# Turning the cross output and the residual by halves, with low parts and copies in a new order

## What was changed

For the attention output, the first half is turned before the last head's products, then the first chunk of xo0 runs, and then the second half is turned. For the residual, the first half is turned before the last two chunks of xo1 instead of the last one, and the second half after the first chunk of g0. The first chunk's low part is made on VectorE instead of GpSimd. Low parts and rounded copies of other chunks change places with their neighbours on VectorE and ScalarE.

```diff
@@ -171,7 +171,7 @@
     n_chunks = len(chunks)
     n_ctx = tiles["ctx"][1]
 
-    on_pool = [n == P and c < tiles[f"xbc{XBC_ORDER[2]}"][0] or n != P and c % 3 == 0 and c < tiles[f"xbc{XBC_ORDER[0]}"][0] for c, (_, _, _, _, n) in enumerate(chunks)]
+    on_pool = [n == P and c < tiles[f"xbc{XBC_ORDER[2]}"][0] or n != P and c and c % 3 == 0 and c < tiles[f"xbc{XBC_ORDER[0]}"][0] for c, (_, _, _, _, n) in enumerate(chunks)]
     lo_count = [sum(x == on_pool[c] for x in on_pool[:c + 1]) for c in range(n_chunks)]
 
     ctx = ExitStack()
@@ -1134,6 +1134,9 @@
                 turn_row(ps[:, 2 + half, :], tmp[:, 1, half * 512:(half + 1) * 512], 4).then_inc(c_t, 1)
             read_out(pe, "mem2a", "mem2b", "mem3a", "mem3b")
             for h in range(XH):
+                if h == XH - 1:
+                    pe.wait_ge(c_fin, 2)
+                    stationary(6, o_tok, (0,))
                 if h % 2 == 0:
                     pe.wait_ge(c_cp, h // 2 + 1)
                 for m in range(MT):
@@ -1141,18 +1144,22 @@
                               xv[:, m, h * XD:(h + 1) * XD], start=(m == 0), stop=(m == MT - 1))
                 if h % 2:
                     last.then_inc(c_pv, 1)
-            for half in range(2):
-                pe.wait_ge(c_fin, half + 2)
-                stationary(6, o_tok, (half,))
-            gemm("xo0", **from_set(6))
+            gemm("xo0", only=0, **from_set(6))
+            pe.wait_ge(c_fin, 3)
+            stationary(6, o_tok, (1,))
+            for i in range(1, tiles["xo0"][1]):
+                gemm("xo0", only=i, **from_set(6))
             for i in range(tiles["xo1"][1]):
-                if i == tiles["xo1"][1] - 1:
+                if i == tiles["xo1"][1] - 2:
 
                     pe.wait_ge(r_add, 3)
                     stationary(7, xres, (0,))
                 gemm("xo1", only=i, **from_set(6))
+            gemm("g0", only=0, **from_set(7))
             pe.wait_ge(r_add, 4)
             stationary(7, xres, (1,))
+            for i in range(1, tiles["g0"][1]):
+                gemm("g0", only=i, **from_set(7))
 
 
             def turn_hidden(c):
@@ -1178,7 +1185,6 @@
                         last = mm(dst, hT_L[:, k, :], w, start=False, stop=(k == FT - 1))
                     last.then_inc(w_used, 1)
 
-            gemm("g0", **from_set(7))
             gemm("u0", **from_set(7))
             for c in range(1, FFC):
                 gemm(f"g{c}", **from_set(7))
@@ -1459,8 +1465,8 @@
                     gate(0)
             act.wait_ge(b_fin, 1)
             act.activation(sm_(BSNK, HEADS), sm_(BSNK, HEADS), ACT.Exp).then_inc(b_fin, 1)
+            gate(1)
             round_past("gate1")
-            gate(1)
 
             def rounded_set(s, halves=(0, 1)):
                 for half in halves:
@@ -1540,9 +1546,8 @@
                 act.activation(g_a, g_a, ACT.Sigmoid).then_inc(g_sig, 1)
                 round_past("dsa0", max(1 - i, 0))
             round_past("dsa0")
-            round_past("dsa1", 2)
+            round_past("dsa1")
             nc.scalar.preload_act_table_set("natural_log_exp_and_others")
-            round_past("dsa1")
 
             def keys_out(i):
                 done(act, f"mem{i}")
@@ -1589,7 +1594,7 @@
                 act.activation(xv[:, m, 0:512], bank_of(f"mem2{'ab'[m]}"), ACT.Copy, scale=sm_(MRS + m)).then_inc(free[m], 1)
 
             for i in range(2):
-                round_past(f"xq{i}", i)
+                round_past(f"xq{i}", 2 * i)
                 done(act, f"xq{i}")
                 if i == 0:
                     act.wait_ge(r_rs, 4)
@@ -1609,8 +1614,9 @@
                 act.activation(pT[:, 0, half * 512:(half + 1) * 512], ps[:, 2 + half, :], ACT.Copy).then_inc(c_cp, 1)
             rounded_set(6)
             round_past("xo0")
+            round_past("xo1", 2)
+            rounded_set(7, (0,))
             round_past("xo1", 1)
-            rounded_set(7, (0,))
             rounded_set(7, (1,))
             round_past("xo1")
             round_past("g0", 3)
@@ -1690,6 +1696,8 @@
             dve.wait_ge(s_pcol, 2)
             for i in range(NB):
                 gained(i)
+                if i == 0:
+                    rest_chunks(1)
                 if i < 2:
                     rest(i)
                 if i < NB - 1:
@@ -1906,9 +1914,12 @@
             for u in range(PAIRS):
                 b_max(u)
                 if u == 0:
+                    rest_past("gate3", 1)
+                    memory_gain(1)
+                if u == 1:
                     rest_past("gate3")
-                    memory_gain(1)
-                rest_chunks(c_sliding + u + AHEAD)
+                if u:
+                    rest_chunks(c_sliding + u + AHEAD)
 
             dve.wait_ge(tk_val, 8)
             dve.tensor_scalar(sc[:, :], sc[:, :], -NEG, NEG, ALU.mult, ALU.add).then_inc(masked, 1)
@@ -2037,12 +2048,13 @@
             dve.wait_ge(d_skip, 1)
             dve.wait_ge(st_tr, 4)
             dve.tensor_tensor(y_tok[:, :], skip, q_tok[:, :], ALU.add).then_inc(d_fin, 1)
+            rest_past("dsa0")
 
             dve.wait_ge(g_sig, 2)
             read_out(dve, "swa0", "swa1")
             dve.tensor_tensor(merged[:, :], merged[:, :], gates[:, D:2 * D], ALU.mult).then_inc(g_swa, 1)
             dve.wait_ge(g_swa, 1)
-            rest_past("dsa0")
+            rest_past("dsa1", 2)
             merge(0, "dsa", 0, 0)
             rest_past("dsa1", 1)
             dve.wait_ge(d_y, 4)
@@ -2112,9 +2124,11 @@
                 a, h2 = slice(half * 512, (half + 1) * 512), half * (XH // 2)
                 dve.wait_ge(c_cpq, half + 1)
                 dve.tensor_tensor(tmp[:, 1, a], q_tok[:, a], q_tok[:, a], ALU.mult).then_inc(c_q, 1)
+                if half == 0:
+                    rest_past("xq1", 2)
                 dve.wait_ge(c_q, 2 * half + 1)
                 dve.tensor_reduce(sm_(CSS + h2, XH // 2), by(tmp[:, 1, a], XH // 2), AXX, ALU.add).then_inc(c_q, 1)
-                rest_past("xq1", 2 - 2 * half)
+            rest_past("xq1")
             dve.wait_ge(c_q, 6)
             dve.tensor_tensor(by(q_tok[:, :], XH), by(q_tok[:, :], XH), wide(sm_(CSS, XH), [P, XH, XD]), ALU.mult).then_inc(c_q, 1)
             rest_past("mem3", 2)
@@ -2140,13 +2154,14 @@
                 dve.wait_ge(c_pv, half + 1)
                 dve.tensor_tensor(by(o_tok[:, half * 512:(half + 1) * 512], 2), by(ps[:, 6 + half, :], 2),
                                   wide(sm_(CREC + 2 * half, 2), [P, 2, XD]), ALU.mult).then_inc(c_fin, 1)
-            rest_set(6)
+                rest_set(6, (half,))
             rest_past("xo0")
             residual(1, "xo", 0)
+            rest_past("xo1", 2)
+            gained_set(7, (0,))
             rest_past("xo1", 1)
-            gained_set(7, (0,))
+            rest_set(7, (0,))
             residual(1, "xo", 1)
-            rest_set(7, (0,))
             gained_set(7, (1,))
             rest_set(7, (1,))
             rest_past("xo1")
```

## The program it belongs to

```python
def memory_cross_attention(u, m, wq, wkv, q_norm, k_norm, wo):
    q = _rms((u @ wq).reshape(b, s, XA_HEADS, XA_HEAD_DIM), q_norm)
    kv = (m @ wkv).reshape(b, m.shape[1], 2, XA_HEADS, XA_HEAD_DIM)
    k = _rms(kv[:, :, 0], k_norm)
    v = kv[:, :, 1]
    logits = jnp.einsum('bshd,bmhd->bhsm', q, k).astype(jnp.float32) * XA_HEAD_DIM ** -0.5
    p = jax.nn.softmax(logits, axis=-1).astype(v.dtype)
    o = jnp.einsum('bhsm,bmhd->bshd', p, v).reshape(b, s, XA_HEADS * XA_HEAD_DIM)
    return o @ wo

def swiglu_ffn(u, w_gate_up, w_down):
    gu = u @ w_gate_up
    return (jax.nn.silu(gu[..., :D_FF]) * gu[..., D_FF:]) @ w_down

# in reference():
    merged = g[:, :, 0] * y_dsa + g[:, :, 1] * y_swa + g[:, :, 2] * y_ssm
    x = x + merged @ w_out[i]
    x = x + memory_cross_attention(_rms(x, norm_xa[i]), _rms(mem, norm_mem[i]), ...)
    x = x + swiglu_ffn(_rms(x, norm_ffn[i]), ffn_w_gate_up[i], ffn_w_down[i])
```

## Baseline

| what | value |
|---|---|
| time, median of 3 runs | 612.02 us (611.93 to 613.49) |
| time of the profiled execution | 614.57 us |
| its span (slowest core, others from 608.6) | 612.7 us |
| TensorE (PE) busy | 593.1 us, 97% |
| VectorE (DVE) busy | 456.2 us, 74% |
| ScalarE (ACT) busy | 413.6 us, 68% |
| GpSimd (POOL) busy | 66.3 us, 11% |
| DMA moved | 112.42 MB, mean 183 GB/s |

### One profiled run, no edit

One profiled execution on the slowest core, in us unless ns is written; L12 is line 12 of the kernel. 1 busy time (PEld: TensorE's weight loads), 2 busy tenths in 40 slices (PEclk: granted clock), 3 DMA queues, 4 the chain that ended last, 5 costly groups with the idle time before them and its releaser, 6 DMA issues.

```text
span 612.7 us, 8423 instructions; the slowest of 8 cores (608.6 to 612.7 us)
## 1 busy us (share of the span) xinstructions
PE 593.1 (97%) x3167; PEld 501.1 (82%) x3167; DVE 456.2 (74%) x531; ACT 413.6 (68%) x589; POOL 66.3 (11%) x168
## 2 busy tenths in 40 slices
PE   7999999999999999999999999989999999999997
PEld 7998987888888888788789889867868777788886
DVE  4686788553335499998876765899798958899995
ACT  5777565787757447879786554857646546978883
POOL 3011351232212101010031000000000000000000
PEclk9999999999999999999999999999999999999999
DMA  8934693312111119897332330669999757999980
GB/s 244 284 132 135 207 238 116 101 36 61 43 35 34 35 34 275 256 300 234 103 110 99 105 103 27 192 195 285 330 277 344 273 182 251 331 346 313 331 308 34
DMA packets 31848, 112.42 MB, mean 183 GB/s; under 512 B 3776, under 2 KB 4288, under 8 KB 31808
## 3 DMA queue, kind: packets, MB, share of 16 engines
q1 hardware_dynamic: 31808, 111.89, 57.8%
HBM read 111.35 MB, written 0.52 MB: 183 GB/s over the span
## 4 chain that ended last, share of the span: by engine, by line
PE 72%; DVE 13%; DMA 6%; ACT 6%; issue 3%; SPq 0%; DVEq 0%; ACTq 0%
PE ps L656 22%; PE ps L681 7%; PE ps L835 6%; PE ps L836 6%; PE ps L837 6%; DMA wraw<-in_wstream 6%; DVE wL L1660 5%; PE ps L1003 4%; ACT wH L1219 2%; PE ps L859 2%; PE ps L1177 2%; PE ps L1176 1%; PE ps L1178 1%; PE ps L934 1%; PE ps L935 1%
## 5 line engine op out<-in xcount | busy, mean ns | idle before, releaser
L1660 DVE TENSOR_TENSOR wL<-wraw,wH 128x1024 fp32r<-128x1024 f32 x145 | 175.9, 1244 | 13.0 <-ACT wH L1219 10.8
L1219 ACT ACTIVATE wH<-wraw 128x1024 fp32r<-128x1024 f32 x151 | 155.2, 1053 | 26.9 <-PE ps L656 9.8
L1829 DVE SCALAR_TENSOR_TENSOR acc<-ps,pcol,acc 128x1023 f32<-128x1023 f32 (+5 forms) x36 | 41.3, 1149 | 59.4 <-ACT acc L1323 58.6
L835 PE MATMUL ps<-uH,wH 128*128 128x512 f32 x160 | 64.2, 401 | 0.6 <-DVE sc L1778 0.6
L837 PE MATMUL ps<-uH,wL 128*128 128x512 f32 x160 | 63.2, 395 | 0.0
L836 PE MATMUL ps<-uL,wH 128*128 128x512 f32 x160 | 63.2, 395 | 0.0
L656 PE MATMUL ps<-wH,a1H 128*128 128x512 f32 (+1 forms) x144 | 56.6, 393 | 1.7 <-DVE a1L L1941 0.8
L1660 DVE TENSOR_TENSOR wL<-wffn,wH 128x1024 fp32r<-128x1024 f32 x45 | 52.8, 1221 | 5.6 <-ACT wH L1219 4.0
L656 PE MATMUL ps<-wH,a0H 128*128 128x512 f32 x128 | 52.3, 409 | 3.9 <-DVE wL L1660 2.9
L656 PE MATMUL ps<-wL,a1H 128*128 128x512 f32 (+1 forms) x144 | 55.4, 385 | 0.0
L656 PE MATMUL ps<-wH,a1L 128*128 128x512 f32 (+1 forms) x144 | 55.1, 383 | 0.0
(11 more groups left out here) (329 smaller groups left out, 1249.6 us busy)
## 6 DMA issues: line engine op xcount, KB each, us to landing
wraw<-in_wstream SPq DMA_DIRECT2D x151, 512.0 KB, 6.2
wffn<-in_wstream SPq DMA_DIRECT2D x45, 512.0 KB, 13.5
xin<-in_x_win SPq DMA_DIRECT2D x4, 512.0 KB, 8.1
wraw<-in_wstream SPq DMA_DIRECT2D x4, 344.0 KB, 9.3
kvt<-in_x_win SPq DMA_DIRECT2D x2, 512.0 KB, 8.6
sc<-in_x_win SPq DMA_DIRECT2D x2, 512.0 KB, 9.0
mtok<-in_mem SPq DMA_DIRECT2D x2, 512.0 KB, 7.6
sc<-in_bar SPq DMA_DIRECT2D x1, 512.0 KB, 5.7
```

Source lines behind the costliest of these rows:

```text
L835: mm(dst, w, uH[:, b0:b1, k, :], start=(k == 0), stop=False)
L1219: act.activation(hi, src, ACT.Copy).then_inc(w_hi, 1)
L1660: dve.tensor_tensor(lo, src, hi.bitcast(F32), ALU.subtract).then_inc(w_lo_d, 1)
L1829: dve.scalar_tensor_tensor(out=acc[:, t % 2, a + back:S], in0=conv_out(t)[:, 0:S - a - back], scalar=col(CW + tap * XC + j), in1=acc[:, t ...
```

## On the chip

New time over old: 1.0082, so slower.

| | before | after |
|---|---|---|
| time, median of 6 runs each | 612.46 us (611.93 to 613.49) | 617.54 us (five from 616.66 to 617.95, one 629.13) |
| ratio, 95% interval | | 1.0082 (1.0068 to 1.0095) |
| time of the profiled execution | 614.57 us | 617.42 us |
| span, slowest core | 612.7 us | 615.5 us |
| span, all cores | 608.6 to 612.7 us | 613.2 to 615.5 us |

One of the six runs after was disturbed (629.13 us) and is not in the ratio; without it the median after is 617.42 us. The spans of the slowest cores differ by less than the times do, because in the profile of before one core alone lay 2.7 us above the next. The medians of the two dies moved from 609.3 and 609.1 us to 613.8 and 614.3 us.

The account below looks back on a forecast made before the run. The prediction took TensorE, busy 97% of the span where the change acts, as the bound. Gains of 0.5 (output), 0.5 (residual), 0.5 (start) and 0.2 us (copies) sum to 1.7 against 612.0; it forecast 610.4 us, range 608.8 to 612.0.

Parts of the forecast that it names:

- TensorE sets the end: Where the change acts, TensorE is busy 97% of the span, so only its short idle stretches can be won.
- the residual's halves: Between last xo1 and first g0 product: a g0 chunk covers the residual's addition; 0.7 of 1.25 us comes back, 0.5 won.
- the output's halves: At the attention output, ahead of xo0: 0.2 to 0.3 of 0.85 us of waits comes back, 0.5 us won.
- the start: At the start, the first low part leaves GpSimd; the subtraction into uL took 1.89 us, next 1.23; about 0.5 us won.
- the earlier low parts around dsa1 and mem0: Ahead of ssm0: they remove TensorE waits of up to 1.8 us, but VectorE has no idle time; nothing counted.
- the copies of gate1 and xq1: Moved copies of the gate1 and xq1 chunks give perhaps 0.2 us.
- the strongest way to the other side: Reordered low parts late for xo1 or g0 chunks, each costing up to a 1.2 us subtraction, twice beyond gains: 613.5 us.

## Review

### Why the prediction was wrong

Forecast were 610.4 us, in a range of 608.8 to 612.0, with a chance of 0.06 for slower; measured were 617.54 us against 612.46, slower by 0.8% (ratio 1.0082, 1.0068 to 1.0095).

Below, the tail is the stretch from VectorE's first write of the attention output to the first of its last two additions to the residual, 110.1 us before and 115.4 us after in the median of the cores. The products xo0 and xo1 use the attention output, and g0 is the first product that uses the new residual.

**The main cause.** The change lets VectorE make the low part of a weight chunk, the third one of g0, between the first half of the new residual, multiplied by the gains of its norm, and that half's low part a1L. That weight chunk must be rounded by ScalarE first, and ScalarE rounds it behind a1H. So a1L, which the next product of TensorE needed, stood behind two engines' work on a chunk that was needed only two chunks later. ScalarE had been idle for 2.96 us ahead of a1H; that its copy alone, put ahead of a1H again, would have cured about half of this is an estimate and was not tried. TensorE waited 3.13 us there instead of 1.05 us (0.78 ahead of the turn and 0.27 behind it), and on seven of eight cores then ran for some microseconds at half its clock. With a1L moved ahead of that chunk on VectorE and nothing else changed, the wait was 1.09 us, no core lost clock in that stretch, the tail fell from 115.4 to 112.5 us and the ratio from 1.0082 to 1.0030. With the residual's part put back altogether the tail was 110.8 us and the ratio 0.9999. So of the 5.3 us lost, 2.9 come from that one place in VectorE's order, 1.7 more from the rest of the residual's part, and 0.7 are what the output's part cost when it stood alone.

The clock, as the windows show it: after the wait of 3.17 us core 7 was granted 0.50 from 513.7 to 519 us, which is the 1.2 GHz level, and a matmul of 512 columns started every 0.43 us instead of every 0.23. The Trainium skill ("TensorE: Matmul & The Clock Gate", section "What's actually happening") says that a clock gate in front of the array passes half of the pulses when the engine has not been busy of late. By that rule a long wait is paid for twice, and the trace agrees: in the profiled execution the tail grew by 3.9 us on the core that kept its clock and by 4.5 to 5.6 us on the seven that did not.

Point by point:

- *That TensorE sets the end and only its idle stretches count.* It does set the end, but its clock counts as well: up to 1.7 us of the loss are products at half the clock, and the prediction has no term for it.
- *That the residual's halves win 0.5 us, as a chunk of g0 covers the second addition and the second half's low part comes 0.7 us late.* This is the step that failed. It added up how long gain, copy and low part take, but not what the fixed order of VectorE and ScalarE puts between them. The sum has no term for the first half, which was taken as ready at the first g0 product; it came 3.13 us late, and 1.09 us late even with a1L moved ahead, as two weight chunks (2.36 us), the gain and the copy lie between. The size for the second half was close: 0.89 us late against 0.7.
- *That the output's halves win 0.5 us.* This failed too. The forecast was that of 0.85 us of waits only 0.2 to 0.3 would come back. The first half's low part still came late, by 0.64 us instead of 0.50, and the second half's by about 0.27, so 0.91 us of waits were left. (Its own terms, 2.0 us needed and 1.85 covered, give 0.15 us, not 0.2 to 0.3.) The first xo0 product does come 0.65 us earlier (497.56 - 494.65 = 2.91 against 3.56 us from the start of the tail), but 0.44 of that is a turn that only moved behind it. And the second half's copies now come later, four weight chunks pile up on VectorE behind them, and the residual's first addition comes 0.87 us later than before (11.13 against 10.26 us). With the residual's part put back, the tail was 0.7 us longer than before, not shorter.
- *That the start wins 0.5 us, since a subtraction on VectorE slowed down by GpSimd's work beside it would take 1.23 instead of 1.89 us.* The 1.89 us were those of the slowest core. Two others took 1.90 us, and on these three GpSimd's subtraction ran beside it for its first 0.8 us; on the other five GpSimd's had ended by then, and it took 1.23 us already. After, those three take 1.23 us as well. On core 0 the first window's product started at 11.77 instead of 12.30 us, but a later one waited for GpSimd's next low part and started at 16.64 against 16.47 us. The tail starts only 0.1 us earlier in the median of the cores.
- *That the earlier low parts around dsa1 and mem0, ahead of ssm0, win nothing, as VectorE has no idle time there and only the wait at a1L would grow.* Right in the outcome: VectorE had one gap of 0.43 us from 386 to 415 us before. The wait that grew was another one, though. TensorE's waits there sum to 2.4 us before (core 0: 1.0 and 0.8 us for weight chunks, 0.6 for a1L) and to 2.3 us after (1.1 us for y_tok at the turn, 0.6 for a weight chunk, 0.6 for a1L).
- *That the copies of gate1 and xq1 win 0.2 us.* Nothing: TensorE's waits between 285 and 385 us sum to 1.2 us in both, and the tail starts no earlier.
- *That the strongest way to the other side was low parts that come late, 613.5 us.* The kind was right, the size and the chance of 0.06 were not. Each late part was priced at one subtraction of 1.2 us. A late one costs the other engine's copy ahead of it as well, VectorE being idle 1.64 us for it, and the clock behind it. The 613.5 us do not follow from their terms either: two subtractions on top of 612.0 us with nothing won give 614.4, and on top of the sum of 610.3 they give 612.7.

What moving a1L leaves, 112.5 - 110.1 = 2.4 us in the tail, is spread: a first half 1.09 us late, a turn that waits 0.36 us, a second half 0.88 us late and 0.38 us for a weight chunk, 2.71 us against 1.05 us of waits before; the last product of xo1 0.17 us later; and some 0.6 us around these stops, as TensorE stops four times instead of twice and the rows' waits do not hold all that a stop costs (two products around a wait of 0.88 us start 1.27 us apart, and the next one 0.31 us behind them, where 0.23 is usual). The output's 0.7 us are no further term: they are the 0.17 us and a longer wait at the residual's second turn, which these waits replace. With the second addition moved ahead too, the turn's wait went and the tail was 112.0 us. That every one of these follows from the halving was not tried one by one.

### What to carry to other kernels

When a wait of the busiest engine is to be covered by turning or copying a half earlier, write down the order of the helping engines around it too, and look for an instruction that waits for another engine and stands ahead of the one that the busy engine needs: it costs both engines' work, not its own alone. A low part that another product needs two chunks later belongs behind the one that is needed now. And price a wait of some microseconds on TensorE with its clock: here the wait cost 2.1 us more than before by itself and up to 1.7 us again behind it. And follow a product that comes earlier to the end of its stage: here one came 0.65 us earlier, and the last product of that stage 0.17 us later.

### What the runs showed of the hardware

The same program with nearly the same wait did not lose its clock on every core. In one profiled execution of each kernel: after waits of 3.1 to 3.2 us seven of eight cores fell to 0.50 for a while and one did not fall; after waits of 2.44 to 2.47 us, in the kernel with the output's turns put back, four of eight fell; after waits of 1.07 to 1.09 us, with a1L moved ahead, none did. How long the low clock lasted differed as well: core 3 shows 0.83 already from 515 to 517 us, core 7 still 0.50 from 517 to 519 us. The clock could also fall with TensorE already back at work: with the output's turns put back, core 0 started five products 0.23 to 0.30 us apart after its wait of 2.45 us, and the next ones 0.42 us apart. As the metric is the slowest of eight cores, the worst case of the eight is what counts.
